# First modulation by row slices of w_ada, masks ahead of the first rstd, and doubling levels that add the former sum

### Which function is being tuned?

```python
mod = (jax.nn.silu(c) @ P["w_ada"][l] + P["b_ada"][l])[:, None, :]
sh1, sc1, g1, sh2, sc2, g2 = jnp.split(mod, 6, axis=-1)
h = modulate(x, P["norm_mix_g"][l], sh1, sc1)      # rms_norm(x, g) * (1 + sc1) + sh1
proj = h @ P["w_in"][l]
...
def step(S, inp):                                  # wkv7_scan, one token
    r_t, w_t, k_t, v_t, kk_t, a_t = inp
    sa = jnp.einsum("bhvk,bhk->bhv", S, kk_t)
    S = (S * w_t[:, :, None, :] - sa[..., None] * (kk_t * a_t)[:, :, None, :]
         + v_t[..., None] * k_t[:, :, None, :])
    return S, jnp.einsum("bhvk,bhk->bhv", S, r_t)
```

### Which lines change?

The first modulation is loaded in eight slices of 128 rows by 2,048 columns, one contiguous 8 KB piece for each partition, and summed over the slices in one PSUM bank, in four row groups. After the last slice the four quarters are copied out by ACT and DVE (two each), turned by sixteen transposes, and get their bias in one operation. x's second tile is loaded after the sixth slice, where it came after the seventh. POOL makes all masks before the first rstd. In the scan the products with 1 + L2 and 1 + L4 become products with L2 and L4, and DVE adds the former sum when it reads PSUM; L4 and Y4T are copied out by ACT, and X2 and Q2 are now DVE's.

```diff
+QUARTER_ROWS = [slice(32 * q, 32 * q + 2) for q in range(4)]
...
     def load(self, sp, s):
         self.rows_s.wait(sp, "rows", s - self.NW + 1)
-        sp.dma_start(self.w[:, s % self.NW], self.src[:, :, s * SLICE:(s + 1) * SLICE]).then_inc(self.loaded[s], 16)
+        sp.dma_start(self.w[:, s % self.NW, :], self.src[:, s, 0:self.COLS]).then_inc(self.loaded[s], 16)
     def make_rows(self, pe, s):
         pe.wait_ge(self.loaded[s], 16)
-        self.mod_s.wait(pe, "mod", s - 1)
-        for kk in range(KD):
-            for half, rows in enumerate(HALF_ROWS):
-                mm = pe.matmul(self.ps[s % 2][rows, 0:P], self.k.sil[:, :, kk], self.w[:, s % self.NW, kk, half * P:(half + 1) * P],
-                               start=(kk == 0), stop=(kk == KD - 1))
+        for q, rows in enumerate(QUARTER_ROWS):
+            mm = pe.matmul(self.ps[0][rows, :], self.k.sil[:, :, s], self.w[:, s % self.NW, q * 512:(q + 1) * 512], start=(s == 0), stop=(s == KD - 1))
         self.rows_s.done(mm, "rows", s + 1)
-    def keep(self, act, s):
-        self.rows_s.wait(act, "rows", s + 1)
-        self.turned_s.wait(act, "turned", s - 1)
-        for half, rows in enumerate(HALF_ROWS):
-            ins = act.activation(self.rows[:, s % 2, half * P:(half + 1) * P], self.ps[s % 2][rows, 0:P], ACT.Copy)
-        self.kept_s.done(ins, "kept", s + 1)
-
-    def turn(self, pe, s):
-        self.kept_s.wait(pe, "kept", s + 1)
-        for j in range(2):
-            mm = pe.transpose(self.ps[s % 2][:, SLICE + 2 * j:SLICE + 2 * j + 2], self.rows[:, s % 2, j * P:(j + 1) * P], self.k.ident[0:2, 0:2])
-        self.turned_s.done(mm, "turned", s + 1)
-
-    def add_bias(self, dve, s):
-        self.turned_s.wait(dve, "turned", s + 1)
-        self.mod_s.done(dve.tensor_tensor(self.k.mod[:, 2 * s:2 * s + 2, :], self.ps[s % 2][:, SLICE:SLICE + 4].rearrange("p (j g) -> p j g", g=2),
-                                          bc(self.k.vec[:, 2 * s:2 * s + 2], 2), ALU.add), "mod", s + 1)
+    def keep(self, eng, copy, quarters):
+        self.rows_s.wait(eng, "rows", KD)
+        for q in quarters:
+            copy(self.rows[:, q * 512:(q + 1) * 512], self.ps[0][QUARTER_ROWS[q], :]).then_inc(self.kept, 1)
+
+    def turn(self, pe):
+        pe.wait_ge(self.kept, 4)
+        for j in range(16):
+            mm = pe.transpose(self.ps[1][:, 2 * j:2 * j + 2], self.rows[:, j * P:(j + 1) * P], self.k.ident[0:2, 0:2])
+        mm.then_inc(self.turned, 1)
...
                 for s in range(m.NW):
                     m.load(sp, s)
                 load_x(sp, 0)
-                for s in range(m.NW, FIRST_SL - 1):
+                m.load(sp, m.NW)
+                load_x(sp, 1)
+                for s in range(m.NW + 1, KD):
                     m.load(sp, s)
-                load_x(sp, 1)
-                m.load(sp, FIRST_SL - 1)
...
-                rstd(0)
-                rstd(1)
                 for name, base in (("lt", 0), ("le", 1)):
                     step(pool.tensor_copy(wide[name], pair[:, :]))
...
                 k.made_total = n[0]
-                for t in range(2, N):
+                for t in range(N):
...
-                for s in range(FIRST_SL):
-                    if s + 1 < FIRST_SL:
-                        m.make_rows(pe, s + 1)
-                    m.turn(pe, s)
-                    if s == FIRST_SL - 1:
-                        turn(0)
-                        turn(1)
+                for s in range(1, KD):
+                    m.make_rows(pe, s)
+                m.turn(pe)
+                turn(0)
+                turn(1)
...
-                for s in range(5):
-                    m.keep(act, s)
                 squares(0)
-                m.keep(act, 5)
-                m.keep(act, 6)
                 act.wait_ge(ext_written, 16)
                 squares(1)
-                m.keep(act, 7)
+                m.keep(act, lambda o, i: act.activation(o, i, ACT.Copy), (0, 2))
                 act.wait_ge(v, GAIN)
                 act.wait_ge(made, k.made_total)
                 affine(0)
...
-                for s in range(5):
-                    m.add_bias(dve, s)
                 normed(0)
-                m.add_bias(dve, 5)
-                m.add_bias(dve, 6)
                 normed(1)
-                m.add_bias(dve, 7)
-                m.mod_s.wait(dve, "mod", FIRST_SL)
+                m.keep(dve, dve.tensor_copy, (1, 3))
+                dve.wait_ge(m.turned, 1)
+                dve.tensor_tensor(k.mod[:, 0:16, :], m.ps[1][:, 0:32].rearrange("p (j g) -> p j g", g=2), bc(k.vec[:, 0:16], 2), ALU.add).then_inc(v, 1)
+                dve.wait_ge(v, 3)
                 dve.tensor_scalar(k.gain1[:, :, :], k.mod[:, 8:16, :], 1.0, None, ALU.add).then_inc(v, 1)
...
         go_on_beside()
         for g in GROUPS_R:
             a.wait(pe, ("N2", g), turn)
-            v.wait(pe, ("IL2", g), turn)
+            v.wait(pe, ("L2", g), turn)
             product(x, 1, self.N2, self.L2, ("L4", g), g)
             o.wait(pe, ("X1", g), turn)
-            product(y, 0, self.IL2, self.X1, ("X2", g), g)
+            product(y, 0, self.L2, self.X1, ("X2", g), g)
         go_on_beside()
         for g in GROUPS_R:
-            v.wait(pe, ("IL4", g), turn)
-            a.wait(pe, ("X2", g), turn)
-            product(x, 0, self.IL4, self.X2, ("X3", g), g)
+            a.wait(pe, ("L4", g), turn)
+            v.wait(pe, ("X2", g), turn)
+            product(x, 0, self.L4, self.X2, ("X3", g), g)
...
         for g in GROUPS_R:
-            v.wait(pe, ("IY2T", g), turn)
+            v.wait(pe, ("Y2T", g), turn)
             a.wait(pe, ("Y2", g), turn)
             product(x, 1, self.Y2, self.Y2T, ("Y4T", g), g)
             o.wait(pe, ("Q1", g), turn)
-            product(y, 1, self.IY2T, self.Q1, ("Q2", g), g)
+            product(y, 1, self.Y2T, self.Q1, ("Q2", g), g)
         go_on_beside()
         for g in GROUPS_R:
-            v.wait(pe, ("IY4T", g), turn)
-            a.wait(pe, ("Q2", g), turn)
-            product(x, 0, self.IY4T, self.Q2, ("Q3", g), g)
+            a.wait(pe, ("Y4T", g), turn)
+            v.wait(pe, ("Q2", g), turn)
+            product(x, 0, self.Y4T, self.Q2, ("Q3", g), g)
...
-        def with_one(out, s, name, g):
-            op(dve.tensor_tensor(self.mine(out, g), self.slot(self.x[g], s), bcm(k.ii[:, :], 2 * CH), ALU.add), (name, g))
+        def added(out, bank, s, x, name, g):
+            op(dve.tensor_tensor(self.mine(out, g), self.slot(bank[g], s), self.mine(x, g), ALU.add), (name, g))
...
         for g in GROUPS_R:
             p.wait(dve, ("L2", g), turn)
             copy(self.L2, 0, "L2", g)
-            with_one(self.IL2, 0, "IL2", g)
...
         for g in GROUPS_R:
             p.wait(dve, ("X2", g), turn)
-            with_one(self.IL4, 1, "IL4", g)
+            o.wait(dve, ("X1", g), turn)
+            added(self.X2, self.yb, 0, self.X1, "X2", g)
...
         for g in GROUPS_R:
             p.wait(dve, ("X3", g), turn)
-            copy(self.X3, 0, "X3", g)
+            added(self.X3, self.x, 0, self.X2, "X3", g)
...
         for g in GROUPS_R:
             p.wait(dve, ("Y2T", g), turn)
             copy(self.Y2T, 0, "Y2T", g)
-            with_one(self.IY2T, 0, "IY2T", g)
...
         for g in GROUPS_R:
-            p.wait(dve, ("Y4T", g), turn)
-            with_one(self.IY4T, 1, "IY4T", g)
+            p.wait(dve, ("Q2", g), turn)
+            o.wait(dve, ("Q1", g), turn)
+            added(self.Q2, self.yb, 1, self.Q1, "Q2", g)
...
         for g in GROUPS_R:
             p.wait(dve, ("Q3", g), turn)
-            copy(self.Q3, 0, "Q3", g)
+            added(self.Q3, self.x, 0, self.Q2, "Q3", g)
...
         for g in GROUPS_R:
-            p.wait(act, ("X2", g), turn)
-            copy(self.X2, 0, "X2", g)
+            p.wait(act, ("L4", g), turn)
+            copy(self.L4, 1, "L4", g, self.x)
...
         for g in GROUPS_R:
-            p.wait(act, ("Q2", g), turn)
-            copy(self.Q2, 1, "Q2", g)
+            p.wait(act, ("Y4T", g), turn)
+            copy(self.Y4T, 1, "Y4T", g, self.x)
```

More of the change, by code:

```diff
@@ L121, in bcm @@
     return ap.unsqueeze(1).broadcast_to([ap.shape[0], m, ap.shape[1]])
-SLICE = 2 * P
-FIRST_SL = 16 * P // SLICE
 HALF_ROWS = (slice(0, 2), slice(32, 34))
+QUARTER_ROWS = [slice(32 * q, 32 * q + 2) for q in range(4)]
 LATE_HALVES = [(KEY0, NKEY // 2), (KEY0 + NKEY // 2, NKEY // 2)]
@@ L188 @@
     NW = 5
+    COLS = 16 * P
     def __init__(self, ctx, nc, k):
@@ L193, in __init__ @@
         self.room = ExitStack()
-        self.w = self.room.enter_context(nc.sbuf_tensor("ada_w", [P, self.NW, KD, SLICE], F32))
+        self.w = self.room.enter_context(nc.sbuf_tensor("ada_w", [P, self.NW, self.COLS], F32))
         self.ps = [ctx.enter_context(nc.psum_tensor(f"mod_ps{i}", [P, 512], F32)) for i in range(2)]
-        self.loaded = [ctx.enter_context(nc.semaphore(f"ada_loaded{i}")) for i in range(FIRST_SL)]
```

(27 more changed lines are left out.)

### Where does the old version spend its time?

How to read it: one execution, slowest core, us unless ns; L and a number is a source line. 1 busy time by engine, 2 the same in 40 slices (tenths; PEclk the granted TensorE clock), 3 DMA queues, 4 the chain that set the end, 5 groups by cost and what they waited for, 6 DMA issues and landing times. The chain is left out here.

```text
span 1485.0 us, 44310 instructions; the slowest of 8 cores (1468.1 to 1485.0 us)
## 1 busy us (share of the span) xinstructions
PE 1318.1 (89%) x19809; PEld 1194.6 (80%) x19809; DVE 751.8 (51%) x1699; ACT 513.3 (35%) x1144; POOL 323.0 (22%) x295
## 2 busy tenths in 40 slices
PE   4499999989999999999999989986536795999997
PEld 3398899988888898888889878875524695999996
DVE  0374443455654545454554445553546764666564
ACT  1474431223333333333333223322105643444433
POOL 0200001043343434244443223221102201000001
PEclk9699999999999999999999999998676897999998
DMA  8463132122221221122222245322164344455550
GB/s 237 121 201 102 55 110 74 50 58 61 64 75 37 65 61 55 51 66 62 63 74 62 59 118 147 103 75 52 12 174 148 116 138 113 142 164 164 161 166 32
DMA packets 210441, 144.33 MB, mean 97 GB/s; under 512 B 14038, under 2 KB 201796, under 8 KB 210252
## 3 DMA queue, kind: packets, MB, share of 16 engines
q1 hardware_dynamic: 166652, 109.36, 25.8%
q10 hardware_dynamic: 43600, 32.14, 7.4%
HBM read 119.14 MB, written 22.35 MB: 95 GB/s over the span
## 5 line engine op out<-in xcount | busy, mean ns | idle before, releaser
L783 PE MATMUL wkv_front<-h_hi_late,w_hi 128*128 128x400 f32 (+1 forms) x328 | 113.2, 345 | 0.0
L783 PE MATMUL wkv_front<-h_hi_late,w_lo 128*128 128x400 f32 (+1 forms) x328 | 111.0, 338 | 0.0
L783 PE MATMUL wkv_front<-h_lo_late,w_hi 128*128 128x400 f32 (+1 forms) x328 | 110.5, 337 | 0.0
L760 POOL TENSOR_TENSOR w_lo<-w_raw,w_hi 128x1024 fp32r<-128x1024 f32 x33 | 78.9, 2390 | 129.0 <-ACT w_hi L755 120.6
L2317 DVE TENSOR_TENSOR ff_lo<-ff_raw,ff_hi 128x1024 fp32r<-128x1024 f32 x64 | 78.4, 1225 | 42.0 <-ACT ff_hi L2266 42.0
L2027 PE MATMUL ff_ps<-h_hi,ff_hi 128*128 128x288 f32 x256 | 78.2, 305 | 14.0 <-DVE h_lo L2333 14.0
L2266 ACT ACTIVATE ff_hi<-ff_raw 128x1024 fp32r<-128x1024 f32 x64 | 67.5, 1054 | 55.8 <-PE ff_ps L2027 48.9
L1361 DVE TENSOR_TENSOR wkv_one_power<-wkv_x,two_identities 128x256 f32<-128x256 f32 x136 | 56.8, 419 | 50.3 <-PE wkv_x L1219 25.0
L2027 PE MATMUL proj_ps<-h_hi_late,h_hi_early 128*128 128x400 f32 (+1 forms) x216 | 78.4, 363 | 0.0
L2027 PE MATMUL proj_ps<-h_lo_late,h_hi_early 128*128 128x400 f32 (+1 forms) x216 | 77.9, 361 | 0.0
L2027 PE MATMUL proj_ps<-h_hi_late,h_lo_early 128*128 128x400 f32 (+1 forms) x216 | 77.7, 360 | 0.0
(11 more groups left out here) (354 smaller groups left out, 3642.2 us busy)
## 6 DMA issues: line engine op xcount, KB each, us to landing
ff_raw<-in_w_ff SPq DMA_DIRECT2D x64, 512.0 KB, 4.1
w_raw<-in_w_in ACTq DMA_DIRECT2D x30, 512.0 KB, 4.2
w_raw<-in_w_ada SPq DMA_DIRECT2D x22, 512.0 KB, 5.1
ada_w<-in_w_ada SPq DMA_DIRECT2D x8, 1024.0 KB, 15.6
x_rows<-in_x_window SPq DMA_DIRECT2D x16, 512.0 KB, 4.1
rows_mixed<-keep_proj SPq DMA_DIRECT2D x14, 576.0 KB, 4.5
w_raw<-in_w_in SPq DMA_DIRECT2D x12, 512.0 KB, 6.3
proj_mixed<-in_w_ada SPq DMA_DIRECT2D x10, 512.0 KB, 4.3
```

The lines of the kernel that those rows point to most:

```text
L760: pool.tensor_tensor(self.lo[:, n % 2], self.raw[:, n % 2], self.hi[:, n % 2].bitcast(F32), ALU.subtract).then_inc(self.lo_made, 1)
L783: mm = pe.matmul(self.bank(g)[:, 0:w], weights[:, n % 2, kk, :], h[:, kk, :], start=(kk == 0 and j == 0), stop=last)
```

### What were the times without the change?

| what | value |
|---|---|
| time, median of 3 runs | 1481.0 us (1479.08 to 1482.42) |
| the profiled execution: its time, span of its slowest core | 1486.77 us, 1485.0 us |
| spans of the eight cores | 1468.1 to 1485.0 us |
| PE busy, whole span | 1318.1 us (89%) |
| DVE, ACT, POOL busy | 751.8, 513.3, 323.0 us |
| granted TensorE clock, slowest core | 0.939 |
| sums with the identity on DVE (L1361) | 136 of 128x256, 419 ns each, 56.8 us |
| PE's waits for those sums, 285 to 900 us | 1.1 us, 2 times |
| loads of w_ada's first columns | 8 of 1024.0 KB, median 15.6 us from issue to landing |

### Faster or slower?

New time over old: 0.9914, so faster.

| what | before | after |
|---|---|---|
| time, median of 5 runs each | 1482.42 us | 1468.59 us (1464.97 to 1470.99) |
| ratio, 95% interval | | 0.9914 [0.9897, 0.9931] |
| the profiled execution: its time, span of its slowest core | 1486.77, 1485.0 us | 1470.23, 1468.3 us |
| spans of the eight cores | 1468.1 to 1485.0 us | 1451.4 to 1468.3 us |
| PE, DVE, ACT, POOL busy, slowest core | 1318.1, 751.8, 513.3, 323.0 us | 1307.8, 728.9, 512.0, 324.0 us |

The kernel is faster by 0.86%, or 13.8 us by the medians; the interval is 10 to 15 us. One run of before at 1530.21 us was disturbed, and is left out of the ratio. The profiled execution of before lies 4 us above its median, so the 16.7 us between the two spans are not taken for the gain.

What follows compares the result with a forecast made beforehand. The opening was taken as bound by a chain through the last w_ada slice and POOL's masks, the scan by a nearly full TensorE. Opening 14 us plus scan 2 us: 1481 less 16 is 1465 us, between 1457 and 1474.

Steps and rivals of the forecast that it cites:

- the first projection product is the end of a chain: Opening: product follows ACT's first affine by 16.9 us; TensorE then nearly full until about 880 us, so its shift reaches the end.
- 7 us stay behind the last slice: Opening, last slice of w_ada to ACT's first affine: 7 us remain; with slices arriving as before, affine at 50 us.
- The forecast's list: Opening, work put behind the last slice: eight-row sum, four copies, sixteen transposes, bias and gain, 7 us together.
- the transfers quicken to about 320 GB/s and end near 35 us: Opening's loads: about 320 GB/s with all eight cores loading, so 9.5 MB end near 35 us instead of 43 us.
- The 263 GB/s that the forecast set out from: Opening's loads before the change: rate with 1 KB packets, set against 437 GB/s in a later burst with longer rows.
- The 8 us credited to it: Opening: gain from quicker transfers, ending near 35 us instead of 43 us, another 8 us.
- the opening is worth 14 us: Opening: 6 us from the earlier affine and 8 us from quicker transfers, 14 us in sum.
- masks made first are what frees the chain: Opening: POOL's masks made first leave the chain before ACT's affine, since POOL was idle before; affine 6 us earlier.
- where 6 us was put: Opening: affine at 50 us, 6 us earlier, with masks first, 7 us behind the last slice and slices arriving as before.
- the scan is worth 2 us although DVE loses 28 us of work: Scan: half of DVE's 136 sums go, but VectorE is half idle and the products stay the same in number; 2 us.
- The step that put it mostly in the first and last turns: Scan: the 2 us fall mostly in first and last turns, where no projection work fills the waits.
- The list of PE's waits: Scan: TensorE busy 579.9 of 595 us; its waits for the sums with one are 1.1 us.

### Why was the prediction right, and which of its terms were off?

The main cause of the gain is the opening: ACT's first affine (the operation that applies the modulation to the first tile of x) no longer stands behind a late last slice of w_ada and POOL's masks, and starts at 41.9 us instead of 54.3 us on the mean of the cores. With the opening's part of the change alone the kernel took 0.9912 of its time before (13.2 us less), with the scan's part alone 0.9982 (2.7 us less), with both 0.9914 (13.8 us less by the medians). Each of these gains is known to some 3 us. The time came to 1468.6 us where 1465 us was forecast, a gain of 13.8 us where 16 us was forecast.

- That the first projection product is the end of a chain, and that a shift of it passes on to the end: held, not in full. The product came 12.5 us earlier on the mean of the cores, and the scan 10.8 us. Of the 1.7 us between, 1.6 us are given back behind the first 110 products, where PE catches up with the loads: it waits 2.5 us for the low halves of the weights, where it waited 1.4 us.
- That 7 us stay behind the last slice: held, at 7.3 us from the start of its sum to the affine, but partly by luck. The forecast's list ended with bias and gain, and the gain is ready at 40.8 us, 6.2 us behind the start of the sum. The last 1.1 us are a wait that the list didn't have: the transposes of x, which PE takes only after those of the modulation, though x's second tile has been scaled since 32.1 us on the slowest core.
- That the transfers quicken to about 320 GB/s and end near 35 us: held, at 327 GB/s in the stretch from 18 to 34 us, mean of the cores, and a last sum from 34.6 us. (The 263 GB/s that the forecast set out from were the lowest core's; the mean was 280 GB/s.) The 8 us credited to it were a little too many: the last sum moved by 7.1 us. Of that, 5.1 us go when each slice comes in two transfers of 1 KB packets, and 1.9 us of these come back when the same two transfers have 4 KB packets. So at least 1.9 us are the length of the packets; 3.2 us are the length or the number of transfers; and the last 2.0 us, or less, belong to the rest of the change.
- That the opening is worth 14 us: held in time (13.2 us, 10 to 16 us by its interval), but the step was too large in the trace, where 10.8 us are left at the scan's start. The term was read on the slowest core of one execution, whose first projection product, at 73.0 us, came 1.8 us later than the mean of the eight, and it had no entry for what is given back. Shorter last turns, told of below, made up for it; nothing in the prediction named them, so that the sum came this close is in part luck.
- That masks made first are what frees the chain: they do so alone, and aren't needed in the change. With the masks first and nothing else the kernel took 0.9951 (7.0 us less, where 6 us was put). With everything changed but the masks left behind the first two rstd (POOL's powers that norm x's first two tiles) it took 0.9909, no worse than with them first, since x's second tile then arrives early enough: on the slowest core the masks end at 39.6 us, and the affine starts at 42.3 us. The two ways to take the wait off don't add up.
- That the scan is worth 2 us although DVE loses 28 us of work: held as far as it can be told, at 2.7 us in time (0 to 5 us by its interval) and 3.2 us over twelve turns in the trace. The step that put it mostly in the first and last turns failed: the first turn has 0.6 us of it, turns 2 to 9, which PE fills with projection work, have about 0.3 us each, and turns 10 to 12 nothing. In the one looked at closely this is a single wait of 0.31 us, at the product that had to wait for DVE's sum of a power with the identity. The list of PE's waits, which had 1.1 us for it in all, doesn't show it: the product ahead ends, as modelled, only 0.14 us before.

The last four turns of the scan were 5.9 us shorter in the changed kernel's trace than in that of before (207.3 us instead of 213.2 us). With the opening changed and the scan's code untouched they took 207.4 us, with the scan's change alone 210.5 us. All five kernels with the new opening took 207.3 to 210.4 us, the three without it 210.5 to 213.2 us, so this seems to go with the opening, though the two ranges nearly touch. It isn't the waits for w_ada's later loads that PE has there: they differ from core to core (0.2 to 7.5 us before), but their mean was 2.7 us before and 2.6 us after. What shortened these turns wasn't found, and it isn't counted for the change to the scan.

With 1 KB packets 289 GB/s were moved from 18 to 34 us, with 8 KB packets 327 GB/s, so that the same bytes took 13% longer. The Trainium skill, "DMA: Bandwidth & Descriptors", section "Why small descriptors are slow (HBM only)", names a fixed overhead of some 3 cycles for each packet beside one cycle for each 32 bytes; by that rule, an estimate, the same bytes would take 8% longer in 1 KB packets than in 8 KB packets (35 cycles for 32, against 259 for 256). The trace agrees in direction, with more than the estimate.

### What carries over to other kernels?

Where an engine waits for the later of two things, price each removal with the other left in: here making the masks first was worth 7.0 us alone, and nothing that shows once the second tile of x came earlier. When a chain is fed by DMA while all cores load at once, look at the length of the packets before counting bytes, and at how long the issuing queue is held. Read a milestone on all cores, not on the slowest core of one execution, before its shift becomes the sum: the two slowest cores here even named a cause, the clock, that the mean of the eight doesn't show.

### What did the runs show of the hardware?

With all eight cores loading, from 18 to 34 us and on the mean of the cores, 1 KB packets moved 280 GB/s as column slices (before) and 289 GB/s as row slices, 4 KB packets 321 GB/s, and 8 KB packets 327 GB/s. From 4 KB on little is left to gain in the rate of this stretch, but ahead of 18 us 4 KB packets had moved 4.05 MB where 8 KB packets had moved 4.41 MB. SP's queue, on core 1, was occupied for 13.9 us by 5 MB in 1 KB packets, for 6.9 us in 4 KB packets and for 2.8 us in 8 KB packets.

In the first 3.5 us of the projection, with PE idle for 6.8 us shortly ahead on the slowest core of both kernels, the granted clock was anything from 0.50 to 0.81 by core before, and from 0.50 to 0.74 after.
